# Regrouping the units of a one-layer encoder kernel: own units in runs of eight, and the second mixing one unit behind the first

### What is the reference?

```python
def reference(x, p, norm_g, w_in, ...):                    # S=512 tokens, D=2048, 8 heads of 128
    h = _rms(x, norm_g)
    u = h @ w_in                                            # hq hi hf_fwd hf_bwd hgate nq nk nv ngate m_a m_b
    oa = _hgrn2_bidir(hq, hi, hf_fwd, hf_bwd, lower_f, lower_b)   # gated recurrence both ways
    ya = (_rms(oa, hgrn_onorm) * silu(hgate)) @ w_branch_a
    q, k = _rms(nq, na_qnorm), _rms(nk, na_knorm)
    ob = _neighbourhood_attention(q, k, nv, na_rpb)         # softmax over a 2-D window, 8 heads
    yb = (ob * silu(ngate)) @ w_branch_b
    x = x + (sigmoid(m_a) * ya + sigmoid(m_b) * yb) @ w_out
    g = sigmoid(_rms(x, ple_norm) @ w_ple_gate)
    return x + (p @ w_ple) * g
```

### Which lines change?

The list of units is reordered. In heads 2 to 6 the 16 own units, which stood in groups of 3, 3, 3, 1, 3 and 3 behind each tile, stand in two runs of eight: one behind the two forward gate tiles, one behind the two key tiles. The last head's tiles now come as keys of head 6, four own units, four gate tiles of head 7, two key tiles of head 7 without anything between, and then a run of twelve own units ahead of the first `x` unit. The positions of all small operations are given anew from each head's first tile, and a split may be placed ahead of its unit: that of the first `x` unit stands twelve places behind the last section's start, before the last head's sigmoids on ScalarE. `LAG` goes from 2 to 1, and the projections of p (`G_PLE`, `G_PLE1`) move from the middle of the mixing to behind it. The amount of arithmetic and the bytes loaded stay the same. (Left out of the diff are new positions of the steps that normalise the attention queries.)

```diff
--- before.py
+++ after.py
@@ -69,7 +69,7 @@
  G_OUT, G_OUT1, G_GATE, G_GATE1) = range(20)
 RAW, HIGH = 12, 6
 SPARE = (8, 3, 3, 4, 2)
-LAG = 2
+LAG = 1
 NX = KT // 2
 
 
@@ -85,8 +85,8 @@
 
 SUMS_BEHIND = {(2, 3): 0, (3, 0): 1, (3, 6): 2, (4, 0): 3}
 OWN_FIRST = (0, 0, 0, 0, 0, 6, 10, 7, 7, 2)
-OWN_NEXT = (3, 3, 3, 1, 3, 3)
-OWN_LAST = (4, 0, 1, 3, 0, 3, 0, 5)
+OWN_NEXT = (0, 8, 0, 0, 0, 8)
+OWN_LAST = (0, 4, 0, 0, 0, 0, 0, 12)
 
 
 def unit_plan():
@@ -106,7 +106,8 @@
     tiles(START_TILES + gates[1], OWN_FIRST)
     for h in range(2, H - 1):
         tiles(gates[h] + keys[h - 1], OWN_NEXT)
-    tiles(gates[H - 1] + keys[H - 2] + keys[H - 1], OWN_LAST)
+
+    tiles(keys[H - 2] + gates[H - 1] + keys[H - 1], OWN_LAST)
     assert next(stream, None) is None
     for i in range(NX + LAG):
         if i < NX:
@@ -116,9 +117,8 @@
         for b, n in ((0, i), (1, i - LAG)):
             if 0 <= n < NX:
                 plan.extend(("val", b, k) for k in (2 * n, 2 * n + 1))
-        if i == NX // 2:
-            own(G_PLE, 0, PT)
-            own(G_PLE1, 0, PT)
+    own(G_PLE, 0, PT)
+    own(G_PLE1, 0, PT)
 
     for g in (G_A, G_A1, G_B, G_B1):
         own(g, 0, H)
@@ -142,26 +142,40 @@
 
 
 
-PAIR = [LAST[G_HQ] + 11, LAST[G_NQ] + 12] + [n + 12 for n in O1[2:-1]] + [O1[-1] + 10]
-ATT = [LAST[G_NQ] + 8] + [n + 2 for n in K1[1:]]
-
-
-def after(units, places, **others):
-
-    return [n + others.get(f"h{h}", places) for h, n in enumerate(units)]
-
-
+HEAD = [POS["z", h, 0, 0] for h in range(H - 1)] + [POS["key", H - 2, 0]]
+HQ_END, X0 = LAST[G_HQ], POS["x", 0]
+
+
+def in_head(first, second, place, last, third=None, late=0):
+
+    found = [first, second] + [HEAD[h + late] + place for h in range(2, H - 1 - late)]
+    if third is not None:
+        found[2] = third
+    return found + [HEAD[H - 1] + n for n in last]
+
+
+B2 = HEAD[2]
 AT = dict(
-    scale_zm=after(Z1, 10, h0=3, h1=7, h7=2), scale_zo=after(O1, 4, h0=3), group_sigmoid=after(O1, 7, h0=1, h1=1, h7=6), sigmoids=after(O1, 6, h0=5, h1=5, h7=7), silu=after(O1, 8, h0=9, h1=1, h7=6), floor=after(O1, 6, h0=5, h1=5),
-    own_keys=after(O1, 7, h0=6, h1=6, h7=6), logs=after(O1, 9, h0=8, h1=7, h7=8), cumulate=after(O1, 9, h0=8, h1=8, h7=8), distances=after(O1, 10, h0=9, h1=9, h7=9), far_decays=after(O1, 9, h0=12, h1=13, h7=9), inner_decays=after(O1, 11, h0=17, h1=13, h7=9),
-    far_sides=after(O1, 10, h0=LAST[G_HQ] + 9 - O1[0], h1=13, h7=10), level_sides=after(PAIR, -1), inner=after(PAIR, -1, h0=0, h7=1), sum_pairs=after(PAIR, 0, h0=3, h1=2, h7=3),
-    fold=after(PAIR, 0, h0=5, h1=2, h7=5), place=after(PAIR, 6, h0=9, h1=5),
-    scale_keys=after(K1, 4, h0=3, h1=5, h6=1, h7=2), square_keys=after(K1, 5, h0=9, h1=7, h6=1, h7=3), key_sums=after(ATT, 3, h0=2, h1=4, h6=2, h7=2), score=after(ATT, 4, h0=2, h6=2, h7=2), key_norms=after(ATT, 5, h1=9, h6=2, h7=4),
-    scores=after(ATT, 8, h0=5, h1=9, h6=3, h7=4), soft_exp=after(ATT, 10, h0=11, h1=11, h6=3, h7=5), soft_norm=after(ATT, 10, h0=11, h1=9, h6=4, h7=4),
-    turn_prob=after(ATT, 10, h1=12, h6=9, h7=7), place_soft=after(ATT, 17, h0=14, h1=14, h6=9, h7=8),
+    scale_zm=in_head(Z1[0] + 3, Z1[1] + 7, 11, (11,), B2 + 10), scale_zo=in_head(O1[0] + 3, B2 + 1, 16, (11,)), sigmoids=in_head(O1[0] + 5, B2 + 2, 14, (12,)),
+    floor=in_head(O1[0] + 5, B2 + 3, 17, (13,)), own_keys=in_head(O1[0] + 6, B2 + 3, 17, (13,)), logs=in_head(O1[0] + 8, B2 + 3, 15, (13,)),
+    cumulate=in_head(O1[0] + 8, B2 + 4, 18, (14,)), distances=in_head(O1[0] + 9, B2 + 4, 18, (15,)), far_decays=in_head(O1[0] + 12, B2 + 4, 16, (15,)),
+    inner_decays=in_head(O1[0] + 17, B2 + 5, 17, (15,)), far_sides=in_head(HQ_END + 9, B2 + 5, 19, (16,)), level_sides=in_head(HQ_END + 10, B2 + 5, 19, (16,)),
+    inner=in_head(HQ_END + 11, B2 + 7, 2, (2, 20), late=1), sum_pairs=in_head(HQ_END + 14, B2 + 10, 11, (7, 21), late=1),
+    fold=in_head(HQ_END + 16, B2 + 10, 6, (5, 23), late=1), place=in_head(HQ_END + 20, B2 + 11, 13, (7, X0 - HEAD[-1]), late=1),
+    silu=[HEAD[h] + 18 for h in range(H)],
+    scale_keys=in_head(K1[0] + 3, B2 + 20, 20, (7, 14), late=1), square_keys=in_head(K1[0] + 9, HEAD[3] + 2, 2, (2, 7, 14), late=2),
+    key_sums=in_head(B2 + 7, B2 + 17, 17, (5, 14), late=1), key_norms=in_head(B2 + 11, HEAD[3] + 2, 2, (2, 8, 16), late=2),
+    scores=in_head(B2 + 11, HEAD[3] + 2, 2, (2, 8, 17), late=2), soft_exp=in_head(B2 + 11, HEAD[3] + 2, 2, (2, 8, 18), late=2),
+    soft_norm=in_head(B2 + 12, HEAD[3] + 3, 3, (3, 8, 22), late=2), turn_prob=in_head(B2 + 12, HEAD[3] + 12, 12, (8, 11, X0 + 1 - HEAD[-1]), late=2),
+    place_soft=in_head(B2 + 17, HEAD[3] + 17, 17, (9, 12, X0 + 2 - HEAD[-1]), late=2),
 )
-
-OWN_AT = [LAST[g] + (3, 3, 4)[min(g, 2)] for g in range(G_PLE)]
+assert all(len(places) == H for places in AT.values())
+
+
+SPLIT_AT = list(range(N_UNITS))
+SPLIT_AT[X0], SPLIT_AT[POS["x", 1]] = HEAD[-1] + 12, X0 + 1
+
+OWN_AT = {G_HQ: HQ_END + 3} | {G_HG + n: HEAD[3 + n] + 14 for n in range(4)} | {G_MB: HEAD[-1] + 12, G_MB1: X0 + 1}
 
 
 SPLIT_KINDS = ("z", "key", "x")
@@ -175,7 +189,7 @@
 
 
 
-SPARE_FROM = (max(n for n, unit in enumerate(PLAN) if unit[0] in ("z", "key")), POS["x", 0], POS["x", 0], POS["x", NX - 1], POS["mix", NX - 1])
+SPARE_FROM = (POS["key", H - 1, 1], POS["x", 0], POS["x", 0], POS["x", NX - 1], POS["mix", NX - 1])
 
 
 def raw_plan():
@@ -203,7 +217,7 @@
 NORM_VALUES = (1, 2, 3)
 TURN_ON, COPY_ON = 10, 12
 
-ATT_HALVES = 4
+ATT_HALVES = (HEAD[-1] + 17, HEAD[-1] + 22)
 MERGE_AT = (4, 4, 5, 11)
 RESIDUAL_AT = (2, 3, 3, 11, 12)
 
@@ -613,8 +627,9 @@
             A(lbw[:, 1, :], lbw[:, 0, :], ACT.Exp).then_inc(s["lb_step"], 1)
 
             for u in range(STARTED, N_UNITS):
-                if not PLAIN[u]:
-                    split_hi(u)
+                for v in range(u, N_UNITS):
+                    if not PLAIN[v] and SPLIT_AT[v] == u:
+                        split_hi(v)
                 if u == STARTED:
 
                     act.wait_ge(s["sq_summed"], KT // 4)
@@ -624,7 +639,7 @@
                 for g in (G_HQ, *range(G_HG, G_PLE)):
                     if u == OWN_AT[g]:
                         group_sigmoid(g)
-                if u == LAST[G_NQ] + 6:
+                if u == B2 + 3:
                     act.wait_ge(s["nq_ms"], 1)
                     A(head_rms[:, :], head_rms[:, :], ACT.Sqrt, bias=EPS_P, scale=1.0 / P).then_inc(s["nq_root"], 1)
                 for h in range(H):
@@ -644,15 +659,15 @@
                         far_decays(h)
                     if u == AT["inner_decays"][h]:
                         inner_decays(h)
-                if u == K1[H - 1] + ATT_HALVES:
+                if u == ATT_HALVES[0]:
                     att_high(0, slice(0, (H - 1) * OWN), [("unit_done", K1[H - 1] + 1), ("placed", H - 1)])
                 if u == AT["place"][H - 1]:
                     att_high(0, slice((H - 1) * OWN, H * OWN), [("placed", H)])
-                if u == POS["x", 1]:
-                    att_high(1, slice(0, H * QW), [("p_placed", H)])
                 for i in range(NX):
                     if u == POS["x", i] + 1:
                         mix_copies(0, i)
+                    if u == POS["x", i] + 2 and i == 0:
+                        att_high(1, slice(0, H * QW), [("p_placed", H)])
 
                     if u == POS["mix", i] + (5 if i + LAG < NX - 1 and POS["mix", i] + 5 == POS["x", i + LAG + 1] else 1):
                         mix_copies(1, i)
@@ -661,7 +676,7 @@
                 if u == LAST[G_OH] + NORM_VALUES[2]:
                     act.wait_ge(s["oh_ms"], 1)
                     A(head_rms[:, :], head_rms[:, :], ACT.Sqrt, bias=EPS_P, scale=1.0 / P).then_inc(s["oh_root"], 1)
-                if u == POS["mix", NX - 1] + 1:
+                if u == POS["own", G_PLE, 0]:
                     o_copy(0)
                 if u == LAST[G_ON] + COPY_ON:
                     o_copy(1)
@@ -921,8 +936,9 @@
             STT(gqk[:, :], vec[:, V_QN:V_QN + 1], SCALE, vec[:, V_KN:V_KN + 1], ALU.mult, ALU.mult).then_inc(s["qk_scale"], 1)
 
             for u in range(STARTED, N_UNITS):
-                if not PLAIN[u]:
-                    split_lo(u)
+                for v in range(u, N_UNITS):
+                    if not PLAIN[v] and SPLIT_AT[v] == u:
+                        split_lo(v)
                 if u == STARTED:
                     norms()
 
...
@@ -960,7 +976,7 @@
                 if u == LAST[G_HQ] + 8:
                     dve.wait_ge(s["q_turned"], 1)
                     nc.vector.tensor_copy(by_head(q_t), turned_heads(TURN_BANK)).then_inc(s["q_ready"], 1)
-                if u == K1[H - 1] + ATT_HALVES:
+                if u == ATT_HALVES[1]:
                     att_low(1, 0, slice(0, (H - 1) * OWN))
                 if u == AT["place"][H - 1]:
                     place_hgrn(H - 1)
@@ -998,7 +1014,7 @@
                         sum_pairs(h)
                     if u == AT["place"][h] and h < H - 1:
                         place_hgrn(h)
-                if u == POS["x", 1] + 1:
```

(22 more changed lines are left out.)

### What did one profiled run look like?

The page is one execution under the profiler, slowest core; times in us unless marked ns, Lnnn a source line. Parts: engine busy times, 40 slices in busy tenths (PEclk is TensorE's granted clock), DMA queues, the critical chain, the costliest instruction groups (busy, mean ns, idle before and its releaser), DMA issues.

```text
span 648.7 us, 9722 instructions; the slowest of 8 cores (644.3 to 648.7 us)
## 1 busy us (share of the span) xinstructions
PE 594.5 (92%) x3488; PEld 376.7 (58%) x3488; DVE 227.7 (35%) x392; ACT 218.5 (34%) x291; POOL 10.3 (2%) x22
## 2 busy tenths in 40 slices
PE   2999999999999999999999995989999999977664
PEld 1775466666666666665666764668979953311110
DVE  2964246645445445435435406630020101001001
ACT  3954215544345245245246125352322310000000
POOL 1000000000000000000000000000000000000000
PEclk9999999999999999999999996999999999999999
DMA  7998999987797796896896762699998899999995
GB/s 218 325 309 240 319 337 311 327 225 236 224 280 210 228 282 223 239 283 216 241 288 211 224 207 81 211 320 330 325 335 247 280 333 337 311 336 333 321 334 180
DMA packets 49534, 175.42 MB, mean 270 GB/s; under 512 B 5696, under 2 KB 5696, under 8 KB 49488
## 3 DMA queue, kind: packets, MB, share of 16 engines
q1 hardware_dynamic: 48160, 170.44, 83.6%
q0 software_dynamic: 1328, 4.36, 2.1%
HBM read 173.21 MB, written 1.57 MB: 269 GB/s over the span
## 4 chain that ended last, share of the span: by engine, by line
PE 70%; DMA 12%; SPq 11%; issue 2%; DVE 2%; ACT 2%; DVEq 0%; ACTq 0%
PE ps L1049 16%; PE ps L1058 12%; PE ps L1059 11%; PE ps L1060 11%; SPq L434 11%; DMA w_raw<-weights 10%; PE ps L1090 4%; PE ps L1080 4%; PE ps L1081 3%; PE ps L1082 3%; DMA x_in<-x_feat 2%; PE ps L1153 1%; DVE w_hl L685 1%; PE ps L1132 1%; ACT w_hl L493 1%
## 5 line engine op out<-in xcount | busy, mean ns | idle before, releaser
L1058 PE MATMUL ps<-h_hl,w_hl 128*128 128x512 f32 (+1 forms) x384 | 145.2, 378 | 23.6 <-DVE w_hl L685 21.7
L1059 PE MATMUL ps<-h_hl,w_hl 128*128 128x512 f32 (+1 forms) x384 | 138.6, 361 | 0.0
L1060 PE MATMUL ps<-h_hl,w_hl 128*128 128x512 f32 (+1 forms) x384 | 138.6, 361 | 0.0
L1049 PE MATMUL ps<-w_raw,h_own 128*64 128x512 f32 x512 | 124.6, 601 | 0.0
L1058 PEld LDWEIGHTS ps<-h_hl,w_hl 128*128 128x128 f32 x384 | 74.0, 193 | 65.0 <-issue 55.4
L685 DVE TENSOR_TENSOR w_hl<-w_raw,w_hl 128x1024 fp32r<-128x1024 f32 x54 | 65.8, 1221 | 80.2 <-ACT w_hl L493 80.0
L493 ACT ACTIVATE w_hl<-w_raw 128x1024 fp32r<-128x1024 f32 x54 | 56.1, 1051 | 80.1 <-DMA w_raw<-weights 69.5
L1060 PEld LDWEIGHTS ps<-h_hl,w_hl 128*128 128x128 f32 x384 | 74.1, 193 | 11.1
L1059 PEld LDWEIGHTS ps<-h_hl,w_hl 128*128 128x128 f32 x384 | 74.3, 194 | 10.4 <-issue 1.0
L1049 PEld LDWEIGHTS ps<-w_raw,h_own 128*64 128x64 f32 x512 | 38.5, 136 | 48.6 <-issue 42.5
L580 ACT ACTIVATE mix_t<-ps,vec 128x512 f32<-128x512 f32 x32 | 22.0, 686 | 65.2 <-PE ps L1082 65.2
(11 more groups left out here) (187 smaller groups left out, 639.2 us busy)
## 6 DMA issues: line engine op xcount, KB each, us to landing
w_raw<-weights SPq DMA_DIRECT2D x229, 512.0 KB, 7.6
spare<-weights SPq DMA_DIRECT2D x79, 512.0 KB, 17.7
x_in<-x_feat SPq DMA_DIRECT2D x7, 512.0 KB, 14.0
w_raw<-x_col SPq DMA_DIRECT2D x6, 512.0 KB, 8.8
both<-bias POOLq DMA_DIRECT2D x8, 128.0 KB, 6.0
merge_dram<-g_tmp POOLq DMA_DIRECT2D x4, 256.0 KB, 6.4
spare<-x_col SPq DMA_DIRECT2D x2, 512.0 KB, 17.8
merge<-merge_dram POOLq DMA_DIRECT2D x1, 1024.0 KB, 12.8
```

The lines of the kernel that those rows point to most:

```text
L1049: mm = MM(ps[c * OWN:(c + 1) * OWN, BANKS[g], :], side, raw(u)[:, halves(c)], start=first, stop=last)
L1058: MM(out_ps, hi(u, c), h_hl[:, kk, 0, tok], start=kk == 0, stop=False)
L1059: MM(out_ps, hi(u, c), h_low_tiles(kk)[:, tok.start // OWN:, :], start=False, stop=False)
L1060: mm = MM(out_ps, lo(u, c), h_hl[:, kk, 0, tok], start=False, stop=kk == KT - 1)
```

### How fast was the old version?

| | |
|---|---|
| time, median of 3 runs | 650.5 us (650.5 to 651.57) |
| the profiled execution's own time | 650.26 us |
| span of its slowest core (core 4) | 648.7 us (all cores 644.3 to 648.7) |
| busy: TensorE / VectorE / ScalarE | 594.5 / 227.7 / 218.5 us |
| DMA | 175.42 MB, mean 270 GB/s |
| mean granted TensorE clock, core 4 | 0.991 |

### Did it help?

New time over old: 1.0138, so slower.

The changed kernel took 659.74, 660.32 and 660.45 us where the kernel before took 650.5 to 652.06; the ratio is 1.0138, 95% interval 1.0121 to 1.0155. (Executions in which a die ran at a lowered clock are left out of these and of all later times; the changed kernel had three of them in six.) The forecast was 645 us with a range of 635 to 656, so the time lies outside it and on the other side.

A forecast was written before the change was run, and what follows sets the result against it. TensorE was taken to bound the kernel up to the end of the mixing, with loads setting the pace behind it. Terms: -6.5 - 11 + 15 - 3 = -5.5 us, giving 645 us, range 635 to 656.

The forecast's parts named there:

- The wait ahead of the mixing: Ahead of the first x unit: a new wait of about 13 us plus 2.8 us low clock, 15 us back.
- Load, split and a sigmoid: After the last key tile: load and split of the first x unit, then a sigmoid, counted at 6 us.
- The chain from the sigmoids to the attention's low part: Last head, ahead of the first x unit: some 20 us, covered only by twelve own units and the inner products.
- counter-case: Wait ahead of the x unit grows to 25 us, middle heads' splits late too: about 658 us; slower outcomes 0.27.
- The stall that goes away: Near the last head: TensorE's 8.3 us wait for a key tile's split and 2.8 us of low clock go, 11 us.
- The fewer runs of own units: In the heads: 23 fewer runs of own units at an estimated 0.3 us each save about 6.5 us.
- The loads that run ahead: Before the mixing: the long run lets DMA fill twenty buffers, saving about 3 us of late splits in first x units.

### Why was the prediction wrong?

**The main cause of the outcome.** The change puts the split of the first x unit ahead of the last head's sigmoids on ScalarE, and its load goes to a buffer that opens only when the last key tile is done. In the changed kernel ScalarE stood 30.3 us at that split while the gates' sums lay ready from 381.4 us on; the sigmoids started at 403.8, and TensorE, whose next operation needed squared keys from ScalarE, stood still for 15.5 us and for 2.9 us more before the mixing. With the split alone placed behind the last head's operations the kernel took 648.1 to 648.4 us instead of 659.7 to 660.5; with the load alone issued six places earlier, 645.7. So this costs 12 to 15 us, more than the 9.5 us by which the change is slower.

The mechanism fits what the Trainium skill states in "PSUM — Partial Sum Buffer", section "Engine vs sequencer instructions": ScalarE's and VectorE's queues are strictly first in, first out, and matmuls start and complete in order. By that rule the trace agrees: nothing passed the split in 30.3 us.

**The wait ahead of the mixing: seen, but too small by 5 us, and with the wrong verdict.** The prediction named this wait and put it at 13 us, 15 with the low clock and less the 0.8 us lost there before. Measured were 18.3 us of waiting and about 2.7 us of low clock (24 own multiplies took 7.49 us against 5.65 at full clock in the run with the load issued earlier, and the key sums and scores 0.9 us more), 20.0 us net by the two traces. Two terms were short. Load, split and a sigmoid were set at 6 us after the last key tile and took 11.4 (392.3 to 403.8): 8.0 us for the load alone, and 1.28 us for a load of ScalarE's function table. The chain from the sigmoids to the attention's low part was set at 20 us and took 23.9 (403.75 to 427.69). Its rows show two delays. TensorE, busy until 418.8 us with own multiplies begun at half clock, started the inner products at 420.1, 3.4 us after VectorE had their last input ready. And VectorE took up TensorE's last result 1.9 us late, at 426.2, because the low part of the other heads (2.0 us) and two rows of the last head's softmax (1.1 us) stood ahead of it. The prediction's own counter-case had the wait grow to 25 us and the time to 658 us because the softmax shares both engines, and it gave all slower outcomes a chance of 0.27. The wait grew to 18.3 us, and the softmax accounts for about 1 us of that.

For the table load the Trainium skill ("ScalarE: Activation LUTs", section "What ACT_TABLE_LOAD costs") gives about 1283 ns, and a drain of about 1380 ns beside it. The trace agrees with the first, 1.28 us, and shows no time for the second: the row before ends at 401.85 us and the sigmoid begins at 403.16, so 1.3 us in all is what it cost here.

**The stall that goes away: right.** The prediction took off 8.3 us of waiting for a key tile's split and 2.8 us of low clock. In the changed kernel that wait is gone. The last key tile ends 17.7 us earlier; less 6.3 us for seven own units that moved behind it, 11.4 us are won up to there.

**The fewer runs of own units: the saving is real, but was eaten.** The prediction took 6.5 us for 23 runs fewer. But the 11.4 us just named are the stall's 11.1 and almost nothing else. A middle head became 0.7 us shorter, not 1.2 (48.5 to 47.8 us), because the new positions make TensorE wait 1.2 us in each for the squared keys. Up to the last key tile there were five such waits (6.5 us) and one of 1.6 us for a softmax result, a clock of 0.83 from 130 to 140 us behind it (1.7 us), and waits 1.7 us longer in the first 25 us; the kernel before had 2.2 us of other waits there. By these figures I estimate the work that the longer runs saved at about 10 us. With the key sums of five heads two places later a head took 46.2 us, 2.3 less than before, and the kernel took 652.1 to 653.4 us. So the step failed where it counted the grouping and not the small operations placed anew with it; without their waits the saving was larger than forecast.

**The loads that run ahead: gained and given back.** The prediction took off 3 us because the long run lets the loads fill twenty buffers. The two waits of 0.9 and 1.3 us for late splits that the kernel before had at 428 and 437 us are indeed gone. But TensorE now enters the mixing out of a wait of 2.9 us, and its granted clock was 0.76, 0.50 and 0.89 in the first three stretches of 2 us, which costs 1.7 us. From the first x unit to the end the kernel needed 229.2 us before and 230.1 after: no gain where 3 us were forecast. Later the buffers are full (DMA share 0.59 from 480 to 500 us) and TensorE sets the pace. Putting the second mixing back to two units behind gave 662.2 us, so that part of the change is not the cause either.

**The sum.** Forecast -6.5 - 11 + 15 - 3 = -5.5 us. Measured by stretches -11.4 + 20.0 + 0.9 = +9.5 us. With the split moved behind the last head and the key sums later, both at once, the kernel took 640.0 us (ratio 0.9835, 0.9818 to 0.9853), with the early load in place of the moved split 637.2 (0.979, 0.9774 to 0.9807): the order of the units was worth more than forecast, and two positions turned it into a loss.

### What carries over to other kernels?

An operation hoisted in an in-order engine's stream is safe only if its data are there by then: follow it back to the load, to the buffer that the load needs and to the instruction that opens that buffer, and check that nothing which should run meanwhile stands behind it. When units are regrouped, price each small operation at its new place too (who made its input, how long ago), since a wait of a microsecond per head can cancel the regrouping. And where a prediction names a wait on the critical path, build it from measured pieces with the neighbours' work included, and let the chances follow if the margin is only a few microseconds.

### What did the runs show of the hardware?

The load of the same 512 KB for the x unit took 8.0 us to release ScalarE when eight more loads were issued within 5.5 us behind it (issued 392.80, used 400.79), and at most 4.1 us when issued by itself (367.72, used 371.86). That the later loads slow the earlier one is the likely reading; no run tested it by itself.

Waits of two to three microseconds can cost clock, and need not. With split and key sums moved, TensorE waited 2.5 us ahead of 399.6 us and 2.3 us ahead of the x unit at 404.4, and ran at half the clock far into the mixing (stretch, busy time by engine, clock, DMA share, GB/s):

```profile
404.40:408.00 3.60, 3.60 (x9) 2.83 (x10) 1.23 (x1) 2.01 (x3) 0.58 (x1) 0.50 1.02 371
408.00:410.00 2.00, 2.00 (x6) 1.58 (x5) 0.00 (x0) 0.07 (x1) 0.00 (x0) 0.50 0.96 293
410.00:412.00 2.00, 2.00 (x9) 1.62 (x8) 0.00 (x0) 0.62 (x1) 0.00 (x0) 0.93 0.98 356
```

With the early load and the key sums moved, all eight cores waited 2.84 or 2.85 us ahead of the x unit. On cores 0, 1 and 2 the clock stayed at 1.00 behind it, on the other five it fell to its lower level. Cores 1 and 5, whose x units began at 403.41 and 403.49 us:

```profile
405.00:407.00 2.00, 2.00 (x11) 1.65 (x10) 0.00 (x0) 0.99 (x2) 0.57 (x1) 1.00 1.05 315
405.00:407.00 2.00, 2.00 (x6) 1.52 (x6) 0.00 (x0) 0.55 (x1) 0.57 (x1) 0.50 1.06 346
```

In the kernel before, TensorE entered the mixing behind a wait of 0.84 us, and the clock was 1.00 from 419.4 to 425 us, and 1.00 again behind the waits of 0.9 and 1.3 us. The waits of 1.22 us in the changed kernel's middle heads left it at 1.00 too (160 to 380 us), but behind the one of 1.58 us, which ended at 130.95, it was 0.52 from 132 to 134 us. So the wait ahead of the mixing, shorter by far than the 15.5 us one, can still cost more than its own length: on the changed kernel's slowest core it cost 1.7 us of clock on top of 2.87 us.
